# Streaming split-float weights through four half-chunk slots instead of two whole-chunk slots

### Which function is being tuned?

```python
for i in range(DEPTH):                       # DEPTH = 2
    if i % 2 == 0:                           # qkv: 2048 x 2560, w_o: 2048 x 2048
        mix = sliding_window_gqa(x, a_w_qkv[j], a_sinks[j], a_w_o[j])
    else:                                    # qkv: 2048 x 6144, w_o: 2048 x 2048
        mix = differential_attention(x, b_w_qkv[j], ..., b_w_o[j], lambda_init)
    x = layer_norm(ALPHA * x + mix, ln1_g[i], ln1_b[i])
    ffn = peer_ffn(x, peer_w_q[i], peer_subkeys[i], peer_u[i], peer_v[i])   # w_q: 2048 x 2048
    x = layer_norm(ALPHA * x + ffn, ln2_g[i], ln2_b[i])

def peer_ffn(...):                           # for each token
    q = xc @ w_q                             # 8 heads, 2 halves of 128
    sc = einsum(q, subkeys)                  # top 16 of each half, then top 16 of the 256 sums
    act = gelu(u[experts] . xc)
    return sum((softmax(best) * act) * v[experts])
```

### What was edited?

The ring of two slots with four blocks each becomes a ring of four slots with two blocks each, in the same memory. Every semaphore of the stream counts half-chunks. GpSimd takes one block of each half and VectorE the other, up to and with the fourth router chunk; after that GpSimd takes both. ScalarE casts three halves ahead of a layer, and then in slot i half 2i+3 at the place where the whole chunk was cast, and half 2i+4 ahead of the exponentials. VectorE does the low part of 2i+3 where that of the chunk was, and that of 2i+4 at the end of the slot. TensorE waits for and releases each half.

```diff
@@ -46,7 +46,9 @@
     KK = 4
     CH = KT // KK
     BPG = GROUP // P
-    POOL_KK = 3
+    HK = KK // 2
+    SLOTS = 4
+    POOL_KK = 1
 
 
     POOL_FROM = 1344
@@ -96,15 +98,16 @@
 
     def group_done(l, g):
 
-        return C0[l] + last_chunk(l, g) + 1
+        return 2 * (C0[l] + last_chunk(l, g) + 1)
 
     def dve_shares(l, i):
 
         return i < WQ_SLOT[l] + CH
 
-    def dve_lows(c):
-
-        return sum(dve_shares(l, i) for l in range(DEPTH) for i in range(len(STREAM[l])) if C0[l] + i < c)
+    def dve_lows(h):
+
+        return sum(dve_shares(l, i) for l in range(DEPTH) for i in range(len(STREAM[l])) for half in range(2)
+                   if 2 * (C0[l] + i) + half < h)
 
     def finished(l, i):
 
@@ -157,9 +160,9 @@
 
         K = 1024
         xt = at("xt", 0, [P, T, D])
-        raw = at("raw", 16 * K, [P, 2, KK, GROUP])
-        w_hi = at("w_hi", 32 * K, [P, 2, KK, GROUP], F32R)
-        w_lo = at("w_lo", 48 * K, [P, 2, KK, GROUP], F32R)
+        raw = at("raw", 16 * K, [P, SLOTS, HK, GROUP])
+        w_hi = at("w_hi", 32 * K, [P, SLOTS, HK, GROUP], F32R)
+        w_lo = at("w_lo", 48 * K, [P, SLOTS, HK, GROUP], F32R)
         xT_hi = at("xT_hi", 64 * K, [P, KT, T * P], F32R)
         xT_lo = at("xT_lo", 80 * K, [P, KT, T * P], F32R)
 
@@ -241,7 +244,7 @@
         small_in = sem("small_in")
         gb_in = sem("gb_in")
         sk_in = sem("sk_in")
-        w_in = [sem(f"w_in{r}") for r in range(2)]
+        w_in = [sem(f"w_in{r}") for r in range(SLOTS)]
         hi_done = sem("hi_done")
         lo_pool = sem("lo_pool")
         lo_dve = sem("lo_dve")
@@ -349,15 +352,17 @@
 
             for l in range(DEPTH):
                 for i, (name, col, q, _g) in enumerate(STREAM[l]):
-                    c = C0[l] + i
-                    if c >= 2:
-
-                        sp.wait_ge(hi_done, c - 1)
-                        sp.wait_ge(lo_pool, c - 1)
-                        if dve_lows(c - 1) > dve_lows(c - 2):
-                            sp.wait_ge(lo_dve, dve_lows(c - 1))
-                    src = W[name, l].rearrange("(q k p) n -> q p k n", p=P, k=KK)[q][:, :, col:col + GROUP]
-                    sp.dma_start(raw[:, c % 2], src).then_inc(w_in[c % 2], 16)
+                    src = W[name, l].rearrange("(q k p) n -> q p k n", p=P, k=KK)[q]
+                    for half in range(2):
+                        h = 2 * (C0[l] + i) + half
+                        if h >= SLOTS:
+
+                            sp.wait_ge(hi_done, h - SLOTS + 1)
+                            sp.wait_ge(lo_pool, h - SLOTS + 1)
+                            if dve_lows(h - SLOTS + 1) > dve_lows(h - SLOTS):
+                                sp.wait_ge(lo_dve, dve_lows(h - SLOTS + 1))
+                        sp.dma_start(raw[:, h % SLOTS], src[:, HK * half:HK * (half + 1), col:col + GROUP]
+                                     ).then_inc(w_in[h % SLOTS], 16)
                     if i == 8:
                         if l:
 
@@ -410,15 +415,15 @@
                                pattern=[[1, 2 * P]], channel_multiplier=-1).then_inc(const_pool, 1)
             steps = [0]
 
-            def low_part(l, i):
-
-                c = C0[l] + i
-                share = POOL_KK if dve_shares(l, i) else KK
-                pool.wait_ge(hi_done, c + 1)
-                if c >= 2:
-
-                    pool.wait_ge(w_used, c - 1)
-                r = c % 2
+            def low_part(l, i, half):
+
+                h = 2 * (C0[l] + i) + half
+                share = POOL_KK if dve_shares(l, i) else HK
+                pool.wait_ge(hi_done, h + 1)
+                if h >= SLOTS:
+
+                    pool.wait_ge(w_used, h - SLOTS + 1)
+                r = h % SLOTS
                 pool.tensor_tensor(w_lo[:, r, 0:share, :], raw[:, r, 0:share, :],
                                    w_hi[:, r, 0:share, :].bitcast(F32), ALU.subtract).then_inc(lo_pool, 1)
 
@@ -495,7 +500,8 @@
                         gather_u(0, b * RING, b0 + b, b % 2, rows=range(r, r + 1))
 
                 for i in range(1 if l else 0, len(STREAM[l])):
-                    low_part(l, i)
+                    low_part(l, i, 0)
+                    low_part(l, i, 1)
                     if i == WQ_SLOT[l]:
                         for t in range(T):
                             norm_share(2 * T * l + t, t, gb1)
@@ -533,7 +539,8 @@
                     norm_share(2 * T * l + T + t, t, gb2)
                 if l + 1 < DEPTH:
 
-                    low_part(l + 1, 0)
+                    low_part(l + 1, 0, 0)
+                    low_part(l + 1, 0, 1)
 
         @block.scalar
         def _(a):
@@ -542,13 +549,16 @@
                 a.dma_start(lamv[:, j, :], v[0:1, :].broadcast_to([P, HD])).then_inc(small_in, 16)
             a.dma_start(subg[:], b_subln_g[0:1, :].broadcast_to([P, VD])).then_inc(small_in, 16)
 
-            def high_part(c):
-
-                a.wait_ge(w_in[c % 2], 16 * (c // 2 + 1))
-                if c >= 2:
-
-                    a.wait_ge(w_used, c - 1)
-                a.copy(w_hi[:, c % 2], raw[:, c % 2]).then_inc(hi_done, 1)
+            def high_part(l, n):
+
+                if n >= 2 * len(STREAM[l]):
+                    return
+                h = 2 * C0[l] + n
+                a.wait_ge(w_in[h % SLOTS], 16 * (h // SLOTS + 1))
+                if h >= SLOTS:
+
+                    a.wait_ge(w_used, h - SLOTS + 1)
+                a.copy(w_hi[:, h % SLOTS], raw[:, h % SLOTS]).then_inc(hi_done, 1)
 
             def top_xT(n):
 
@@ -702,7 +712,8 @@
                 move_batch(TB - 1, 0)
 
             a.sem_inc(spread_moved, 2)
-            high_part(0)
+            for n in range(3):
+                high_part(0, n)
             for l in range(DEPTH):
                 if l == 1:
 
@@ -723,8 +734,7 @@
                         top_xT(2 * l + 1)
                     for g in finished(l, i):
                         move_group(l, g)
-                    if i + 1 < len(STREAM[l]):
-                        high_part(C0[l] + i + 1)
+                    high_part(l, 2 * i + 3)
                     s3, s2, s0 = step_at(l, i - 3), step_at(l, i - 2), step_at(l, i)
                     if s3 is not None and l == 0:
 
@@ -739,6 +749,7 @@
                     if s2 is not None:
                         for b in range(place(l, s2)[0] + 1 if l == 0 else 1):
                             move_turned(l, s2, b)
+                    high_part(l, 2 * i + 4)
                     if s0 is not None:
                         exps(l, s0)
                     j = i - WQ_SLOT[l]
@@ -766,7 +777,8 @@
                 for t in range(T):
                     centre(2 * T * l + T + t)
                 if l + 1 < DEPTH:
-                    high_part(C0[l + 1])
+                    for n in range(3):
+                        high_part(l + 1, n)
 
         @block.tensor
         def _(pe):
@@ -809,22 +821,21 @@
 
 
                 name, _col, q, g = STREAM[l][i]
-                c, G = C0[l] + i, G0[l] + g
-                r = c % 2
-                if half == 0:
-                    if q == 0 and G >= 2:
-
-                        pe.wait_ge(proj_free, G - 1)
-
-                    pe.wait_ge(hi_done, c + 1)
-                    pe.wait_ge(lo_pool, c + 1)
-                    if dve_lows(c + 1) > dve_lows(c):
-                        pe.wait_ge(lo_dve, dve_lows(c + 1))
+                h, G = 2 * (C0[l] + i) + half, G0[l] + g
+                r = h % SLOTS
+                if half == 0 and q == 0 and G >= 2:
+
+                    pe.wait_ge(proj_free, G - 1)
+
+                pe.wait_ge(hi_done, h + 1)
+                pe.wait_ge(lo_pool, h + 1)
+                if dve_lows(h + 1) > dve_lows(h):
+                    pe.wait_ge(lo_dve, dve_lows(h + 1))
                 act_hi, act_lo = (oT_hi, oT_lo) if name == "wo" else (xT_hi, xT_lo)
                 by_rows = name == "wo" or (name == "qkv" and l == 1 and g % 3 == 2)
                 lo = 2 * (G % 2)
-                for kk in range(2 * half, 2 * half + 2):
-                    k = q * KK + kk
+                for kk in range(HK):
+                    k = q * KK + half * HK + kk
                     stop = k == KT - 1
                     moving = (act_hi[:, k, :], act_lo[:, k, :])
 
@@ -849,8 +860,7 @@
 
                             last = product(ps[:, lo + b // 2, (b % 2) * 256:(b % 2) * 256 + 256], cols(b * P, P),
                                            moving, k == 0 and b % 2 == 0, stop)
-                if half:
-                    last.then_inc(w_used, 1)
+                last.then_inc(w_used, 1)
 
             def scores(l, s):
 
@@ -1042,15 +1052,16 @@
             v.sem_inc(vrow_begun, 1)
             v.sem_inc(dots_kept, 1)
 
-            def low_part(l, i):
-
-                c = C0[l] + i
-                v.wait_ge(hi_done, c + 1)
-                if c >= 2:
-
-                    v.wait_ge(w_used, c - 1)
-                v.tensor_tensor(w_lo[:, c % 2, POOL_KK:KK, :], raw[:, c % 2, POOL_KK:KK, :],
```

(21 more changed lines are left out.)

### What did one profiled run look like?

The page is one execution under the profiler, slowest core; times in us unless marked ns, Lnnn a source line. Parts: engine busy times, 40 slices in busy tenths (PEclk is TensorE's granted clock), DMA queues, the critical chain, the costliest instruction groups (busy, mean ns, idle before and its releaser), DMA issues.

```text
span 3846.8 us, 38112 instructions
## 1 busy us (share of the span) xinstructions
PE 2096.5 (54%) x11260; PEld 1873.1 (49%) x11260; DVE 2837.2 (74%) x4002; ACT 792.6 (21%) x1413; POOL 2279.1 (59%) x1378
## 2 busy tenths in 40 slices
PE   7767740001112489998888878620001112499996
PEld 7656740001111478887777767520001112488885
DVE  2664699999998855566355553999999997856556
ACT  3433210002223610000344433200011224600000
POOL 4335777777787743443644446777777787633444
PEclk9888875555555689999899988765555555699998
DMA  5224689998898799999443433889988897799997
GB/s 187 84 85 134 255 310 364 377 366 336 336 360 310 260 338 363 365 380 341 164 130 123 132 121 132 306 314 372 380 356 333 336 365 278 257 363 364 370 365 269
DMA packets 258340, 1094.69 MB, mean 285 GB/s; under 512 B 23616, under 2 KB 24256, under 8 KB 191168
## 3 DMA queue, kind: packets, MB, share of 16 engines
q0 software_dynamic: 147456, 805.37, 54.4%
q1 hardware_dynamic: 108768, 283.14, 21.1%
q10 hardware_dynamic: 2016, 4.93, 0.4%
HBM read 1090.73 MB, written 2.10 MB: 284 GB/s over the span
## 4 chain that ended last, share of the span: by engine, by line
DVE 44%; DMA 22%; issue 12%; PE 11%; POOL 6%; ACT 4%; DVEq 1%; POOLq 0%; ACTq 0%; SPq 0%
DVE ring L1254 24%; DMA vring<-in_peer_v_dram,idxs 19%; PE ps L804 3%; PE ps L805 3%; PE ps L806 3%; ACT w_hi L551 2%; DVE ps L1305 2%; POOL w_lo L422 2%; POOL ring L445 2%; DMA ring<-in_peer_u_dram,idxs 2%; DVE rd L1132 1%; DVE rd L1138 1%; ACT prob L622 1%; POOL vring L474 1%; DVE topi L1196 1%
## 5 line engine op out<-in xcount | busy, mean ns | idle before, releaser
L1254 DVE CUSTOM_DVE_ANT_0 ring<-ring,xt 128x2048 f32<-128x2048 f32 x512 | 1220.6, 2442 | 24.3 <-DMA ring<-in_peer_u_dram,idxs 15.0
L445 POOL DMA_INDIRECT ring<-in_peer_u_dram,idxs x512 | 934.5, 1825 | 358.9 <-DVE act L1254 177.7
L975 PE MATMUL ps<-spread,vblk 128*128 (+1 forms) x4096 | 886.6, 380 | 1.6 <-ACT spread L687 1.3
L474 POOL DMA_INDIRECT vring<-in_peer_v_dram,idxs x512 | 493.5, 964 | 617.8 <-DVE ps L1305 517.2
L422 POOL TENSOR_TENSOR w_lo<-raw,w_hi 128x1536 fp32r<-128x1536 f32 (+1 forms) x132 | 543.1, 4115 | 506.8 <-ACT w_hi L551 489.2
L975 PEld LDWEIGHTS ps<-spread,vblk 128*128 128x128 f32 x4096 | 779.2, 190 | 108.8 <-ACT spread L687 1.9
L1302 DVE SCALAR_TENSOR_TENSOR ps<-vring,act,ps 128x512 f32<-128x512 f32 x512 | 386.3, 754 | 436.1 <-DMA vring<-in_peer_v_dram,idxs 432.1
L960 PE MATMUL ps<-onehot 128*128 128x128 f32 x1024 | 236.9, 425 | 828.7 <-ACT spread L687 734.9
L960 PEld LDWEIGHTS ps<-onehot 128*128 128x128 f32 x1024 | 221.6, 328 | 844.4 <-issue 844.4
L804 PE MATMUL ps<-xT_hi,w_hi 128*128 128x256 f32 x1312 | 405.0, 309 | 126.5 <-POOL w_lo L422 107.4
L1052 DVE TENSOR_TENSOR w_lo<-raw,w_hi 128x512 fp32r<-128x512 f32 x108 | 104.6, 969 | 393.7 <-ACT w_hi L551 393.5
(11 more groups left out here) (156 smaller groups left out, 2619.6 us busy)
## 6 DMA issues: line engine op xcount, KB each, us to landing
vblk<-in_peer_v_dram SPq DMA_DIRECT2D x256, 512.0 KB, 6.7
raw<-in_b_w_qkv_dram SPq DMA_DIRECT2D x48, 1024.0 KB, 5.2
raw<-in_peer_w_q_dram SPq DMA_DIRECT2D x32, 1024.0 KB, 5.2
raw<-in_a_w_qkv_dram SPq DMA_DIRECT2D x20, 1024.0 KB, 5.1
raw<-in_a_w_o_dram SPq DMA_DIRECT2D x16, 1024.0 KB, 5.1
raw<-in_b_w_o_dram SPq DMA_DIRECT2D x16, 1024.0 KB, 5.1
ring<-in_peer_u_dram,idxs POOLq DMA_INDIRECT x512, 9.1
vring<-in_peer_v_dram,idxs POOLq DMA_INDIRECT x512, 6.8
```

The lines of the kernel that those rows point to most:

```text
L445: pool.indirect_dma_start(out=ring[:, r, :], out_offset=None, in_=peer_u.rearrange("l e d -> (l e) d"), in_offset=bass.IndirectOffsetOnAxi ...
L474: pool.indirect_dma_start(out=vring[:, r % VRING, :], out_offset=None, in_=peer_v.rearrange("l e (h d) -> (l e h) d", d=VG), in_offset=bas ...
L975: last = pe.matmul(ps[:, c // 2, (c % 2) * T * P:(c % 2 + 1) * T * P], vblk[:, r, c * P:(c + 1) * P], spread[:, :, at_, :], start=first an ...
L1254: v.tensor_tensor_reduce(ring[:, r, :], ring[:, r, :], xt[:, t, :], 1.0, 0.0, ALU.mult, ALU.add, act8[:, r:r + 1]).then_inc(slot_free, 1)
```

### What were the times without the change?

| | |
|---|---|
| median of 3 runs | 3854.72 us (3852.94 to 3859.82) |
| profiled execution, its span | 3846.8 us |
| TensorE busy | 2096.5 us (54%) |
| VectorE busy | 2837.2 us (74%) |
| ScalarE busy | 792.6 us (21%) |
| GpSimd busy | 2279.1 us (59%) |
| GpSimd low part L422, 132 times | 543.1 us, 4115 ns each |
| VectorE low part L1052, 108 times | 104.6 us, 969 ns each |
| ScalarE high part L551, 132 times | 250.9 us, 1901 ns each |

### Faster or slower?

Faster: a run takes 3.4% less time than it did.

The changed kernel took 3728.46 us (median of 4 runs, 3712.57 to 3728.85) against 3856.33 us for the kernel before (4 runs, 3852.94 to 3859.82). The ratio is 0.9662, with a 95% interval of 0.9642 to 0.9682: faster by 128 us. Of the runs further down one, of the kernel with loads of 1 MB, was a slow one (3880 us at a granted clock of 0.69, against 0.76), and the ratios leave it out.

What follows compares the result with a forecast made beforehand. Before the expert part TensorE should bound but a ring of dependences through GpSimd, VectorE and ScalarE does. Gains of 43 us in layer 0 and about 48 in layer 1, together 91, gave 3765 us, range 3735 to 3815.

Steps and rivals of the forecast that it cites:

- one ring: Attention-step slots before the expert part: GpSimd's low part, VectorE's held sum, softmax, exponentials, next cast; 11.9 us a slot, TensorE busy 8.6.
- The failed step: TensorE's idle time, 56 us in layer 0's 90 to 290 us and 61 in layer 1's 1960 to 2300, together 117.
- four fifths: Share of TensorE's idle time given back in the attention-step windows: 43 us in layer 0, about 48 in layer 1.
- the absolute 9.2 us: Forecast length of a layer 0 slot with an attention step, down from 11.9 us.
- The first cut: Attention steps: GpSimd's low part per half falls from 3.93 to about 1.3 us, VectorE's held stretch from 3.4 to about 1.
- The second cut: Attention steps: the coming half's cast moves ahead of the exponentials, preparation running up to three halves ahead; no separate size.
- The forecast loss in the router part: Router part after the attention stream, where GpSimd keeps the whole low part: a few us may come back as waits.
- The way to a slower kernel: VectorE's softmax behind a low part waiting for TensorE, plus two holds: 0.3 us per 132 chunks, about 3895 us; slower 0.04.

### Why was the prediction wrong on the size, and what held?

The kernel was forecast at 3765 us in a range of 3735 to 3815, by 91 us of gain. It took 3728 us, 128 us less than before. The direction was right, and the lower end of the range was 7 us too high.

**The main cause.** The weights' preparation (ScalarE's cast, then the low parts on GpSimd and VectorE) sat in one ring with the attention steps, and the change takes it out: four half-chunk slots let it run up to three halves ahead, and every second cast is done while ScalarE waits for the softmax's maxima. With these two and the old split (three blocks of four on GpSimd, one on VectorE) the kernel took 3756.8 us (ratio 0.9752), about three quarters of the gain; the even split on top of them gives the last 28 us. With the even split alone it took 3795.7 us (0.985), and with the half-chunk slots alone 3809.4 us (0.9879). The parts overlap: on the slots alone the early cast is worth 53 us and the even split 43, both together 81. No run separates the two things that the slots bring, the longer lead and the finer pieces.

**The failed step: a sum of idle time in the windows with attention steps alone.** The sum took no gain for the rest of the weight stream, and there 38.7 us were gained: 8.0 and 7.6 us ahead of the first step of each layer (the heads), 13.1 and 10.0 us from the last step to the layer norm (the tails, where the output projection is). By the windows of the same stretches 28.6 us of them are idle time of TensorE and 10.1 us busy time. This missing term takes the result out of the range.

**The steps: near in size, and partly by luck.** The prediction let TensorE's idle time in these windows shrink by four fifths, 43 us in layer 0 and 48 in layer 1. From the first to the last of the sixteen steps layer 0 gained 40.5 us and layer 1 41.1. But the idle time shrank by little more than half, by 25.3 us (47.7 to 22.5) and 33.7 us (58.9 to 25.2). The other 22.6 us are busy time of TensorE, which the prediction held fixed: the same products took 128.4 us and not 143.6 in layer 0's steps, where the granted clock rose from 0.88 to 0.97, and 250.6 us and not 258.0 in layer 1's, where it rose from 0.92 to 0.94. So of the 120.3 us gained in the profile, 59.0 are the idle time that the prediction meant and put at 91, 22.6 a term that it left out, and 38.7 lie outside its windows; the two medians differ by 8 us more. One count was off too: 90.17 to 268.67 us holds fourteen intervals and not fifteen, so a slot took 12.75 us and not 11.9, with TensorE busy for 9.6 us of it and not 8.6. It fell to 10.06 us, by 2.7 us as forecast, of which 1.7 were idle time; the absolute 9.2 us was not reached.

**Where the stretches outside the steps gained.** With half-chunk slots alone they gained 34.1 us, and with the even split alone 13.6, so most of it comes with the slots. The trace of before had shown where. One place is in the head of layer 0, where ScalarE first moves a finished column group and issues the transfers that spread the keys, and only then casts. Timeline before:

```profile
51.95 1.90 ACT L551 CAST w_hi<-raw 128x2048 fp32r<-128x2048 f32 x1 [3.19 <-issue]
...
53.92 7.82 POOL L422 TENSOR_TENSOR w_lo<-raw,w_hi 128x1536 fp32r<-128x1536 f32 x2 [5.95 <-ACT w_hi L551]
...
57.95 0.55 PE L804 MATMUL ps<-xT_hi,w_hi 128*128 128x256 f32 x1 [3.90 <-POOL w_lo L422]
```

TensorE stood 3.90 us, and behind the pause its clock was down. A window of 5 us there, before (TensorE's matmuls first, the granted clock third from the end):

```profile
58.00:63.00 5.00, 5.00 (x24) 5.00 (x24) 0.40 (x1) 0.00 (x0) 3.74 (x1) 0.50 0.72 214
```

The granted clock was 0.50 (the lower level, 1.2 GHz), with 24 matmuls in 5 us, where from 64 to 68 us it was 1.00 with 36 in 4 us. The two chunks of that place took 9.9 and 8.1 us where 5.8 us is TensorE's pace. In the changed kernel the same moves hold the cast back as well (it starts at 53.41 us, behind 3.25 us of issue), but TensorE keeps 5.8 us through them, at a granted clock of 1.00 (50 to 60 us). It does so too with the half-chunk slots alone, and with the even split alone it does not (9.8 us), so it is the slots that cover them. The other place is the output projection. Before, its later chunks followed each other at 5.5 and 6.5 us in turn, each cast waiting for TensorE and each 4.00 us low part for the cast; after, they come every 5.4 us. Timeline before, then after:

```profile
332.31 1.91 ACT L551 CAST w_hi<-raw 128x2048 fp32r<-128x2048 f32 x1 [4.67 <-PE ps L806]
...
334.30 4.00 POOL L422 TENSOR_TENSOR w_lo<-raw,w_hi 128x1536 fp32r<-128x1536 f32 x1 [2.58 <-ACT w_hi L551]
```

```profile
252.27 1.05 ACT L561 CAST w_hi<-raw 128x1024 fp32r<-128x1024 f32 x1 [1.67 <-PE ps L818]
...
253.40 1.28 POOL L427 TENSOR_TENSOR w_lo<-raw,w_hi 128x512 fp32r<-128x512 f32 x1 [0.93 <-ACT w_hi L561]
```

**The first cut, the shorter hold of VectorE: its length came out, its worth did not.** The prediction said that VectorE's small operation is held until GpSimd's low part ends, and that a third of the work would cut the hold from 3.4 to about 1 us. In both kernels all 32 of these operations end 0.02 to 0.03 us after a low part of GpSimd, and the hold of layer 0's fell to 1.24 us. The low part of one block on GpSimd, put at 1.3 us, took 1.79 us with VectorE's beside it. But a short hold is not yet a short ring. With the half-chunk slots alone the hold was 1.23 us as well, and the steps of both layers together gained 4.4 us. And giving VectorE a block does not take a whole block's time out of the ring, as the two low parts take turns: with two blocks each in whole-chunk slots GpSimd's operation took 3.40 us and the hold 2.32, and from the end of the cast to the end of the hold it was 3.5 us instead of 4.0.

The Trainium skill, page GPSIMD Engine Reference, section 8 (Key points), says that GpSimd shares its SBUF interfaces with VectorE and that they contend when the VectorE instruction is in a 2-port mode or has two SBUF inputs. The trace agrees for layer 0's small operation, a sum of two tensors in SBUF, held for 3.39 us before.

**The second cut, the cast ahead of the exponentials: right and larger than the first.** With that cast alone put back behind the exponentials the kernel took 3766.5 us, 38 us more; putting back the old split alone cost 28 us.

**The forecast loss in the router part did not come.** From the layer norm to the router's last product the changed kernel took 2.4 us less in layer 0 and 9.9 us less in layer 1. A loss came in the expert parts behind them, 9.4 and 3.3 us, which the prediction had as unchanged; what it is from was not tested.

**The way to a slower kernel did not come either.** The prediction feared a softmax on VectorE that stands behind a low part which waits for TensorE. No loss from it shows. That TensorE asks for this softmax only a slot later, by the order of the programs, may be the reason; no run tests it.

### What carries over to other kernels?

When a stage is a ring of in-order engines, look at what stands in each engine's program between two preparations of data: a cast moved into the time in which its engine waits anyway was worth 38 us here, more than the even split of the low part (28 us). Count TensorE's idle time over the whole stream and not only where the worst ring is; the half-chunk slots paid also where single moves of a finished group delayed the preparation by some microseconds (the stretches outside the attention steps gave 38.7 of 120 us). Price TensorE's work at the clock of each stretch: with fewer pauses the same products took 22.6 us less in the attention steps. And when a held operation gets shorter, see what is held in its place. Before work is shared out between GpSimd and VectorE, see in the trace whether they run beside each other or in turns.

### What did the runs show of the hardware?

- VectorE and GpSimd subtracting from SBUF take turns in part. A GpSimd low part of one block takes 1.28 us without VectorE's beside it and 1.79 us when VectorE's of 0.69 us starts with it (first fence, timeline after); with two blocks on each engine it took 3.40 us, where a two-block one without VectorE's beside it took 2.41 us. In the other direction VectorE's low part of one block goes from 0.69 to 3.44 us when GpSimd is ahead of it (second fence, timeline before).

```profile
261.51 0.69 DVE L1063 TENSOR_TENSOR w_lo<-raw,w_hi 128x512 fp32r<-128x512 f32 x1 [0.52 <-ACT w_hi L561]
261.56 1.79 POOL L427 TENSOR_TENSOR w_lo<-raw,w_hi 128x512 fp32r<-128x512 f32 x1 [1.43 <-ACT w_hi L561]
```

```profile
339.81 3.50 POOL L422 TENSOR_TENSOR w_lo<-raw,w_hi 128x1536 fp32r<-128x1536 f32 x1 [1.51 <-ACT w_hi L551]
340.41 3.44 DVE L1052 TENSOR_TENSOR w_lo<-raw,w_hi 128x512 fp32r<-128x512 f32 x1
```

The Trainium skill, page Trainium Architecture — The Big Picture, section What this means for kernel authors, calls the shared port pair an exclusive lock and not a split of bandwidth; the numbers are near that: beside VectorE's 0.69 us GpSimd's operation grew by 0.51 us, and the one of VectorE that began under GpSimd's ended 0.54 us behind it, not far from its own 0.69 us.

- Not every VectorE operation is held. In the timeline before, a reciprocal of 128x4 elements inside a GpSimd low part (from 2151.91 us on, 4.01 us long) took 0.17 us, and the scaling of two columns behind it 3.27 us:

```profile
2152.47 0.17 DVE L1137 RECIPROCAL rd<-rs 128x4 f32<-128x4 f32 x1
...
2152.68 3.27 DVE L1138 TENSOR_SCALAR rd<-rd,sm 128x2 f32<-128x2 f32 x1
```

- The granted clock of TensorE fell to 0.50 behind a pause of 3.90 us, and TensorE then did 24 matmuls in 5 us against 36 in 4 us at 1.00. With fewer pauses the clock of layer 0's attention steps rose from 0.88 to 0.97, and the same products took 128.4 us and not 143.6.

- Layer 0's query, key and value weights landed in 3.7 us by loads of 512 KB and in 5.1 us by loads of 1 MB (medians), but with data asked for this early the kernel's time is the same (3728.5 and 3726.7 us).
